# From RWKV scan to routing in one block: split fp32r products, norm factors applied later, one turning of h

**Profile.** How to read it: one execution, slowest core, us unless ns; L and a number is a source line. 1 busy time by engine, 2 the same in 40 slices (tenths; PEclk the granted TensorE clock), 3 DMA queues, 4 the chain that set the end, 5 groups by cost and what they waited for, 6 DMA issues and landing times. The chain is left out here.

```text
span 1714.3 us, 35168 instructions
## 1 busy us (share of the span) xinstructions
PE 1505.8 (88%) x15789; PEld 1226.4 (72%) x15789; DVE 573.8 (33%) x872; ACT 538.7 (31%) x732; POOL 152.0 (9%) x268
## 2 busy tenths in 40 slices
PE   3999999979999997999995889796597869999990
PEld 2999998879999987999994668685585723333330
DVE  5233234744666653444442110203202201111114
ACT  5455454215667661343432000103101311111111
POOL 1000001002101010000000000000000023333320
PEclk8999999989999998999997999998798679999995
DMA  4233333112333213000002314210132189999944
GB/s 146 75 87 86 87 87 82 37 31 76 91 87 95 84 52 100 4 10 4 4 4 106 127 50 147 98 49 0 31 137 81 53 321 412 394 397 391 348 159 164
DMA packets 147033, 205.39 MB, mean 120 GB/s; under 512 B 23729, under 2 KB 126858, under 8 KB 134346
## 3 DMA queue, kind: packets, MB, share of 16 engines
q1 hardware_dynamic: 130806, 183.23, 30.5%
q0 software_dynamic: 15776, 19.92, 3.4%
q10 hardware_dynamic: 308, 0.09, 0.0%
HBM read 242.53 MB, written 27.23 MB: 157 GB/s over the span
## 5 line engine op out<-in xcount | busy, mean ns | idle before, releaser
L333 PE MATMUL ps<-rounded,w_hi 128*128 128x272 f32 (+1 forms) x1200 | 351.7, 293 | 23.6 <-DVE w_lo L322 16.6
L334 PE MATMUL ps<-rounded,w_hi 128*128 128x272 f32 (+1 forms) x1200 | 349.6, 291 | 0.0
L335 PE MATMUL ps<-rounded,w_lo 128*128 128x272 f32 (+1 forms) x1200 | 348.7, 291 | 0.0
L333 PEld LDWEIGHTS ps<-rounded,w_hi 128*128 128x128 f32 (+1 forms) x1200 | 228.1, 190 | 30.9 <-issue 30.3
L335 PEld LDWEIGHTS ps<-rounded,w_lo 128*128 128x128 f32 (+1 forms) x1200 | 227.7, 190 | 0.3
L334 PEld LDWEIGHTS ps<-rounded,w_hi 128*128 128x128 f32 (+1 forms) x1200 | 227.2, 189 | 0.6
L251 PE MATMUL ps<-arena,ring 128*128 128x272 f32 x768 | 179.9, 396 | 18.3 <-DMA ring<-in_wo_x 9.2
L251 PEld LDWEIGHTS ps<-arena,ring 128*128 128x128 f32 x768 | 146.7, 191 | 51.1 <-DMA ring<-in_wo_x 9.3
L322 DVE TENSOR_TENSOR w_lo<-ring,w_hi 128x1024 fp32r<-128x1024 f32 (+1 forms) x75 | 90.7, 1214 | 182.2 <-ACT w_hi L317 182.2
L317 ACT CAST w_hi<-ring 128x1024 fp32r<-128x1024 f32 (+1 forms) x75 | 77.5, 1038 | 146.1 <-DMA ring<-in_w_in 146.1
L2141 PE MATMUL ps<-arena,lora 128*64 128x512 f32 x384 | 87.7, 598 | 1.5 <-ACT lora L2161 1.5
(11 more groups left out here) (377 smaller groups left out, 2048.3 us busy)
## 6 DMA issues: line engine op xcount, KB each, us to landing
ring<-in_w_in SPq DMA_DIRECT2D x74, 512.0 KB, 3.9
arena<-in_expert_w_gate SPq DMA_DIRECT2D x32, 1024.0 KB, 9.0
arena<-in_expert_w_up SPq DMA_DIRECT2D x32, 1024.0 KB, 11.2
arena<-in_expert_w_down SPq DMA_DIRECT2D x32, 1024.0 KB, 11.6
ring<-in_w_out SPq DMA_DIRECT2D x4, 1024.0 KB, 12.0
ring<-in_wk_x SPq DMA_DIRECT2D x4, 1024.0 KB, 5.2
ring<-in_wv_x SPq DMA_DIRECT2D x4, 1024.0 KB, 5.2
ring<-in_wq_x SPq DMA_DIRECT2D x4, 1024.0 KB, 5.3
```

The source lines that it names most:

```text
L333: pe.matmul(out, w_hi[j][:, k, 0:m], xh, start=(k == 0), stop=False)
L334: pe.matmul(out, w_hi[j][:, k, 0:m], xl, start=False, stop=False)
L335: mm = pe.matmul(out, w_lo[j][:, k, 0:m], xh, start=False, stop=(k == FT - 1))
```

**Old kernel.**

| what | value |
|---|---|
| time, median of 3 | 1720.13 us (1718.56 to 1721.49) |
| profiled execution: time / span | 1715.98 / 1714.3 us |
| PE busy | 1505.8 us (88%) |
| PE weight loads busy | 1226.4 us (72%) |
| DVE busy | 573.8 us (33%) |
| ACT busy | 538.7 us (31%) |
| mean granted clock of PE | 0.936 |
| w_out, wq, wo products (L251), PE busy | 179.9 us for 768 records |
| wk, wv products (L245), PE busy | 57.0 us for 256 records |
| split steps of the input projection (L333, L334, L335) | 1200 each |
| w_in loads | 512.0 KB each, 3.9 us to landing |

**Task.**

```
def trunk_layer(h, mem_k, mem_v, s_h, s_r, buf, lb, lp):
    m, s_h, s_r, buf = parallel_mixers(rmsnorm(h, lp['norm_mix_g']), s_h, s_r, buf, lb, lp)
    h = h + m @ lp['w_out']
    h = h + memory_cross_attention(rmsnorm(h, lp['norm_x_g']), mem_k, mem_v, lp['wq_x'], lp['wo_x'])
    h = h + hier_moe(rmsnorm(h, lp['norm_ffn_g']), lp)
    return h, s_h, s_r, buf

def rmsnorm(x, g):
    return x * lax.rsqrt(jnp.mean(x * x, axis=-1, keepdims=True) + NORM_EPS) * g

def memory_kv(mem, norm_g, wk, wv):
    m = rmsnorm(mem, norm_g)
    return (m @ wk), (m @ wv)            # both are outputs as well, reshaped to 4 heads

def memory_cross_attention(u, mem_k, mem_v, wq, wo):
    q = u @ wq
    attn = softmax(einsum('bthd,bmhd->bhtm', q, mem_k) * (X_HEAD_DIM ** -0.5))
    return einsum('bhtm,bmhd->bthd', attn, mem_v) @ wo
```

**Patch.** The blocks from the RWKV scan to the routing become one. The five square products (w_out, wk, wv, wq, wo) run as 40 units of 128 output features in split form (three fp32r matmuls a step), with weights in a ring of four raw tiles and three rounded ones; unit u + 3 is prepared while u runs. The first half of the first unit is issued in steps inside the last chunk of the scan. m is split chunk by chunk in the scan. The memory is normed on token rows and turned between products' units. h is no longer multiplied by its norm factor: for q and the logits the gain alone is applied (in h's split, and in the router's weights), and the factor of each token enters in the softmax's exponent and on the logits and the token rows. Squares of h are added as its tiles are made. Attention works with two buffers of each kind, with the next tiles' scores issued between. The logits are formed between the units of wo. h alone is turned to token rows, once, and the normed rows come from the same PSUM with a factor (the gain is applied in the experts' `keep_x`, which moves to DVE). Three experts instead of two are loaded before the experts' block. One counting semaphore (`routed`) replaces many of the routing's.

```diff
-        l_sp, l_pe, l_leave = linear([("add", I["w_out"][0], 0, 4, B5, H)])
-        out_units = used[0]
-        m_sp, m_rows_pe, m_leave = linear([("rows", I["wk_x"][0], 0, 4, mem_n, k_mem[0]), ("rows", I["wv_x"][0], 0, 4, mem_n, v_mem[0])])
-        m_act, m_pe, m_dve = norm_stage("mem", memT, mem_n, lambda f: col("norm_mem_g", f), MEM, mem_sq)
...
-        n_act, n_pe, n_dve = norm_stage("x", whole(H), whole(XN), lambda f: col("norm_x_g", f), N, sq_b, scaled=False)
-        l_sp, l_pe, l_leave = linear([("scaled", I["wq_x"][0], 0, 4, XN, B2)])
...
-        l_sp, l_pe, l_leave = linear([("add", I["wo_x"][0], 0, 4, B3, H)])
...
-        n_act, n_pe, n_dve = norm_stage("ffn", whole(H), whole(XN), lambda f: col("norm_ffn_g", f), N, sq_f)
...
+        def split_out_act(act, i):
+            act.wait_ge(S["r_chunk_done"], i + 1)
+            act.copy(rounded_x[B6][:, :, 1 + order_c[i] * CH:1 + (order_c[i] + 1) * CH], chunk(B5, i)).then_inc(S["r_out_hi"], 1)
+        def split_out_dve(dve, i):
+            cols = slice(1 + order_c[i] * CH, 1 + (order_c[i] + 1) * CH)
+            dve.wait_ge(S["r_out_hi"], i + 1)
+            dve.tensor_tensor(rounded_x[B5][:, :, cols], chunk(B5, i), rounded_x[B6][:, :, cols].bitcast(F32), ALU.subtract).then_inc(S["r_out_lo"], 1)
+        RAWS, HIS = 4, 3
...
+        dense = [(kind, f) for kind in "okvqw" for f in range(FT)]
+        ND = len(dense)
+        dense_w = {kind: I[name][0].rearrange("(k p) n -> p k n", p=P) for kind, name in
+                   (("o", "w_out"), ("k", "wk_x"), ("v", "wv_x"), ("q", "wq_x"), ("w", "wo_x"))}
+        dense_x = {"o": (rounded_x[B6], rounded_x[B5]), "k": (mem_hi, mem_lo), "v": (mem_hi, mem_lo),
+                   "q": (rounded_x[XN], rounded_x[B2]), "w": (rounded_x[XN], rounded_x[B2])}
+        U0 = {kind: dense.index((kind, 0)) for kind in "okvqw"}
...
+        def d_bank(u):
+            return 6 if u == 0 else 2 * ((u - 1) % 2)
...
+        def d_load(sp, u):
+            kind, f = dense[u]
+            if u >= RAWS:
+                sp.wait_ge(S["d_prod"], u - RAWS + 1)
+            sp.dma_start(d_raw[u % RAWS], dense_w[kind][:, :, f * P:(f + 1) * P]).then_inc(S[f"d_w{u % RAWS}"], 16)
+        def d_hi(act, u):
+            act.wait_ge(S[f"d_w{u % RAWS}"], 16 * (u // RAWS + 1))
+            if u >= HIS:
+                act.wait_ge(S["d_prod"], u - HIS + 1)
+            act.copy(d_high[u % HIS], d_raw[u % RAWS]).then_inc(S["d_hi"], 1)
+        def d_lo(dve, u):
+            dve.wait_ge(S["d_hi"], u + 1)
+            dve.tensor_tensor(d_low[u % RAWS], d_raw[u % RAWS], d_high[u % HIS].bitcast(F32), ALU.subtract).then_inc(S["d_lo"], 1)
+        def d_steps(pe, u, h, k0=0, k1=FT):
+            kind = dense[u][0]
+            xh, xl = dense_x[kind]
+            cols = slice(0, MEM) if kind in "kv" else slice(1 + h * HALF, 1 + (h + 1) * HALF)
+            out = ps[:, d_bank(u) + h, 0:cols.stop - cols.start]
+            hi, lo = d_high[u % HIS], d_low[u % RAWS]
+            for k in range(k0, k1):
+                pe.matmul(out, hi[:, k, :], xh[:, k, cols], start=(k == 0), stop=False)
+                pe.matmul(out, hi[:, k, :], xl[:, k, cols], start=False, stop=False)
+                mm = pe.matmul(out, lo[:, k, :], xh[:, k, cols], start=False, stop=(k == FT - 1))
             return mm
 
...
+        def d_unit(pe, u):
+            kind, f = dense[u]
+            pe.wait_ge(S["d_lo"], u + 1)
+            if u == 1:
+                pe.wait_ge(S["r_st0"], K)
+                pe.wait_ge(S["r_state_turned"], 2)
+            if u == 2:
+                pe.wait_ge(S["r_o"], K)
+                pe.wait_ge(S["r_u"], K)
+            if u >= 3:
+                wait_left(pe, u - 2)
+            if kind in "kv":
+                if (kind, f) == ("k", 0):
+                    pe.wait_ge(S["d_piece"], 4)
+                d_steps(pe, u, 0).then_inc(S["d_prod"], 1)
+                return
+            if (kind, f) == ("q", 0):
+                pe.wait_ge(S["xl"], FT)
+            d_steps(pe, u, 0)
+            d_steps(pe, u, 1).then_inc(S["d_prod"], 1)
+        def piece_bank(g):
+            return 4 + g % 3
+        def turn_piece(pe, g):
+            b = piece_bank(g)
+            if g >= 3:
+                pe.wait_ge(S["d_piece"], g - 2)
+            if g < 3:
+                pe.wait_ge(S["mem_scaled"], 2)
+                pe.wait_ge(S["r_state_turned"], 2)
+                pe.wait_ge(S["r_ln_var"], K)
+                pe.wait_ge(S["d_left_v"], 1)
+            if g == 4:
                 pe.wait_ge(S["cache_k_in"], 16)
...
+            if g < 8:
+                src = mem_tok if g < 4 else k_cache
+                for f in range(2):
                     for j in range(2):
...
+                        f0 = (2 * (g % 4) + f) * P
+                        mm = pe.transpose(bank[b][:, f * MEM + j * P:f * MEM + (j + 1) * P], src[:, j, f0:f0 + P], ident[:, :])
+            else:
+                f = g % FT
+                wait_left(pe, g)
+                src = kT[0][:, f, :] if g < 16 else vT[f % 2]
+                for j in range(2):
+                    mm = pe.transpose(bank[b][:, j * P:(j + 1) * P], src[:, j * P:(j + 1) * P], ident[:, :])
+            mm.then_inc(S["d_turned"], 1)
+        def mem_piece_act(act, g):
+            act.wait_ge(S["d_turned"], g + 1)
+            for f in range(2):
+                act.activation(mem_hi[:, 2 * g + f, :], bank[piece_bank(g)][:, f * MEM:(f + 1) * MEM], ACT.Copy,
+                               scale=col("norm_mem_g", 2 * g + f)).then_inc(S["mem_hi"], 1)
+        def piece_dve(dve, g):
+            dve.wait_ge(S["d_turned"], g + 1)
+            src = bank[piece_bank(g)]
+            if g < 4:
+                dve.wait_ge(S["mem_hi"], 2 * g + 2)
+                for f in range(2):
+                    last = dve.scalar_tensor_tensor(out=mem_lo[:, 2 * g + f, :], in0=src[:, f * MEM:(f + 1) * MEM], scalar=col("norm_mem_g", 2 * g + f),
+                                                    in1=mem_hi[:, 2 * g + f, :].bitcast(F32), op0=ALU.mult, op1=ALU.subtract)
+            elif g < 8:
+                last = dve.tensor_copy(kT[1][:, 2 * (g % 4):2 * (g % 4) + 2, :], src.rearrange("p (f n) -> p f n", f=2))
+            else:
+                f = g % FT
+                rows = k_rows if g < 16 else v_mem[0]
+                last = dve.tensor_copy(rows[:, :, f * P:(f + 1) * P], src[:, 0:MEM].rearrange("p (j n) -> p j n", j=2))
+            last.then_inc(S["d_piece"], 1)
+        pieces_after = {1: (0, 1, 2), 2: (3,), 4: (4, 5), 5: (6,), 6: (7,)}
+        pieces_after.update({u + 1: (u,) for u in range(U0["k"], U0["q"])})
...
+        def route_logits(pe, f):
+            pe.wait_ge(S["d_left_v"], FT + f + 1)
+            for h in range(2):
+                mm = pe.matmul(bank[6 + h][0:NR, 0:HALF], gw_route[:, f, :], arena[:, H + f, 1 + h * HALF:1 + (h + 1) * HALF],
+                               start=(f == 0), stop=(f == FT - 1))
+            return mm
...
+        def token_rstd(act, rs, b, name):
+            parts = [(rs[:, 0:TT - 1], bank[b][:, 0:TT - 1], eps_c), (rs[0:DEC, TT - 1:TT], bank[b][0:DEC, TT - 1:TT], eps_c[0:DEC])]
+            for dst, src, eps in parts:
+                act.activation(dst, src, ACT.Ln, scale=1.0 / D, bias=eps).then_inc(S[name + "_ln"], 1)
+            act.wait_ge(S[name + "_ln"], 2)
+            for dst, src, eps in parts:
+                act.activation(dst, dst, ACT.Exp, scale=-0.5).then_inc(S[name + "_rs"], 1)
+        def add_h(dve, u):
+            f = dense[u][1]
+            dve.wait_ge(S["d_prod"], u + 1)
+            dve.tensor_tensor(in_halves(arena[:, H + f, 1:1 + N]), in_halves(arena[:, H + f, 1:1 + N]), d_out(u), ALU.add).then_inc(S["d_left_v"], 1)
...
+        def att_exp(act, t):
+            m = tokens(t)
+            act.wait_ge(S["a_nmx"], t + 1)
+            if t >= 2:
+                act.wait_ge(S["a_turned"], t - 1)
+                act.wait_ge(S["a_p"], t - 1)
+            for h in range(XH):
+                act.activation(p_s[t % 2][0:m, h, :], scores_of(t)[:, h, :], ACT.Exp, scale=x_rs_s[0:m, t:t + 1], bias=nmx[t % 2][0:m, h:h + 1],
+                               accum_out=sm[t % 2][0:m, h:h + 1]).then_inc(S["a_exp"], 1)
...
+        def attention_pe(pe):
+            att_scores(pe, 0)
+            att_scores(pe, 1)
+            for t in range(TT):
+                att_turn(pe, t)
+                if t + 2 < TT:
+                    att_scores(pe, t + 2)
+                if t < TT - 1:
+                    att_out(pe, t)
...
+                if not nxt:
+                    pe.wait_ge(S["d_lo"], 1)
+                    pe.wait_ge(S["r_out_lo"], 6)
+                    pe.wait_ge(S["r_oc"], K - 1)
+                    d_steps(pe, 0, 0, 0, 2)
...
+                for u in range(RAWS, U0["w"] + RAWS):
+                    d_load(sp, u)
+                    if u == 10:
```

(149 more changed lines are left out.)

728 lines of the change are left out of this document (352 added, 376 removed).

**Predicted.** TensorE was taken to bound the stretch from the RWKV scan's end to the first expert product; terms of minus 47, 16, 52, 25 and 5, plus 5 for waits, gave minus 140: 1580 us, range 1552 to 1606.

**Outcome.** Faster: a run takes 9.1% less time than it did.

The kernel after takes 1563.24 us (median; 1562.41 to 1564.5) against 1719.35 us before in the same runs: 156.1 us less, a ratio of 0.9093 with a 95% interval from 0.9078 to 0.9109. The profiled executions have spans of 1562.8 and 1714.3 us, so their traces have 151.5 of the 156.1 us between them.

What follows compares the result with a forecast made beforehand.

Steps and rivals of the forecast that it cites:

- Products in split form: Five square products: split steps at 0.376 us bring their sum to 190 us against 237, minus 47.
- The start, from the scan's end to the first product: Gap between scan's end and first product: about 8 us expected instead of 23.7, minus 16.
- From the first product to the last: Between first and last product, besides products: 116 us become 50 for attention and 14 for small work, minus 52.
- Last product and tail: Tail from the last product's end to the first expert product: 77.7 us become about 53, minus 25.
- A third expert loaded ahead: Experts' block: loading a third expert ahead fills a slow start, minus 5 us.
- A loss of 5 us: Memory products: 5 us added for waits of their short units on weights.
- The way to slower that the forecast named: Long unbroken products push TensorE to 1.2 GHz, doubling roughly 250 us; kernel about 1830 us; held unlikely, slower overall 0.02.

**Why the prediction was right, and where its terms were off.**

The gain has no single large cause. In the kernel before, the stretch between the RWKV scan and the experts was one chain on TensorE, 456 us long, in which TensorE worked 356 us; it became 308 us long with 272 of work. Of the 148 us saved there 84 are work and 64 are idle time. What the parts are worth was priced by taking each alone out of the kernel after (1563.2 us): attention in strict order, one tile after the other, plus 43.7 us; plain fp32 products, plus 40.9; weights loaded and split only when the product before has ended, plus 34.3; the three together, plus 109.6. The norm's sums and passes put back before the logits cost 20.7 us more.

These prices are not shares of the 156.1 us gained, though the three together come to 70% of it. The plain products are the old form, but the strict order of attention is not: the kernel before already issued the next tile's scores ahead, and took 14.8 to 15.9 us a tile where the strict order takes 19.7. Nor did it wait for weights between all products, but only at two of them, 7.8 and 9.2 us. With the three parts out, attention up to the last product takes 89.9 us against 81.9 in the kernel before and 46.1 in the kernel after.

1. Products in split form, forecast minus 47: this held. A split step has three fp32r matmuls and takes 0.376 us, and a plain fp32 step of the same 272 columns 0.4545 us (50 us / 110 at a granted clock of 1.00). With plain products, and the splits on ACT and DVE left in, the new kernel lost 40.9 us. It didn't lose all 47, because its plain products ran at 0.99 of the clock, and those of the old kernel, with pauses between them, at 0.96: 128 steps at 0.4545 are 58.2 us, and the three wide products of the old kernel took 60.5, 59.0 and 60.4, together 5.3 us more than three times 58.2. By the Trainium skill, "FP8 and Floating Point Precision", TensorE Precision Notes, true fp32 takes four passes through the array; the trace agrees, with 454.5 ns against four times 272 columns at 2.4 GHz, 453.3 ns. The three fp32r matmuls are farther from that mark: 125.5 ns each (376.5 / 3), where 272 columns at 2.4 GHz are 113.3.

2. The start, from the scan's end to the first product, forecast minus 16: the first product starts after 5.8 us instead of 23.7, minus 17.9. This is read from the two traces; no run took the loading ahead of memory and weights out. What remains is the last chunk's output, which DVE has to split. What the forecast left out is that the eight steps of the first product put into the scan keep TensorE's clock up: the scan itself ends 2.7 us earlier (923.3 against 926.0), though it has more work. With the steps moved behind the scan the kernel took 7.0 us more, 3 of them the steps, and the scan ended at 926.5 us again.

3. From the first product to the last, forecast 293.8 to about 207: it became 198 (929.15 to 1127). The forecast took 178 us of the old stretch as products; its trace has 60.5 + 57.0 + 59.0, so 176.5, a slip of 1.5 us. Attention was forecast at 50 us and took 46.5, with the last tile's outputs (3.7) moved into the last product, so 50.2. The small work between products was forecast at 14 and is about 12. The rest of the miss is the 3 us of steps in the scan, which the sum had not taken off. How the overlap pays was understood only in half. It was priced as TensorE work plus a few us, which came true. But the old kernel was described as one tile after the other, while it had its next scores issued ahead; and in strict order the same attention takes 88.5 us, of which 12 more than in the overlapped form are TensorE's own work, at a granted clock of 0.77 instead of 0.93.

4. Last product and tail, forecast 138.1 to 101: it became 106.4 (1127 to 1233.4), the term that was too hopeful. The logits took 8.7 us and not 7, and the last tile's outputs, 3.7, came in. Behind these outputs the product waited 0.9 us, and its next 14 matmuls came at the lower level of the clock, about every 0.23 us (1134.73 to 1138.07), which cost some 1.5 more. The tail behind the logits took 42 us and not 46. That the norm left the path held: put back ahead of the logits, it cost 20.7 us.

5. A third expert loaded ahead, forecast minus 5: the part from the experts' first turning to the end went from 332.6 to 329.4 us, minus 3.3, with the gain's move to DVE in it. In the old trace TensorE waited there twice for an expert's up weights, 2.2 and 0.6 us, and in the new one it never does. This part wasn't run alone.

6. A loss of 5 us was allowed for TensorE waiting on the weights of the two memory products, whose units are short. It did not come. In the first four products TensorE was busy 150.1 of 151.5 us, at 3.1 us a memory unit with its turning.

The way to slower that the forecast named, a fall to the lower clock under the long unbroken run of products, didn't happen: the granted clock over the products is 0.98, and the mean rose from 0.936 to 0.955. The low figures stand in the stretches with pauses: 0.67 in the scan's last chunk without filling work, 0.77 in attention in strict order. The Trainium skill, "TensorE: Matmul & The Clock Gate", HAM oscillation, tells the same for a matmul kernel that waits on DMA; here the clock fell with waits on ACT and DVE as well, 5.5 us on DVE in each tile of attention.

In sum 140 was forecast and 156.1 measured, inside the range. The spans, 151.5, go into terms as 2.7 (the scan's earlier end) + 17.9 (start) + 95.9 (first product to last) + 31.7 (last product and tail) + 3.3 (experts). That is about 11.5 more than the forecast's 140: 9.1 more in the middle stretch, 2.7 in the scan, 1.9 at the start and the 5 allowed for weights, less 5.4 in the last product and tail and 1.7 in the experts' part. So misses of either sign met, and part of the closeness of the total is luck. The other 4.6 us come from the old kernel's profiled execution, which was faster than its median. With the three parts out, 47 us of the gain stay, and the traces show 44.0 of them: 17.9 at the start, 19.8 in the last product and the tail, close to the 20.7 that the norm cost there, 7.0 between the first product and the first scores, 3.8 in the scan and 3.5 in the experts' part, less the 8.0 by which attention was longer than in the old kernel. What makes up the 7.0 wasn't tried; in the old trace 13.8 us of sums over ones for two norms (3.7 and 10.1) lie there.

**What to carry to other kernels.**

Where one engine is the chain, add up its busy time and its idle time in the stretch first: here 84 of 148 us were work and 64 idle, and a change that had aimed at one of the two would have left half. Price an idle gap of TensorE above its length: four gaps of 24.8 us in all cost 34.3, and TensorE's work behind them took 10.3 us longer in the trace (6.6 in the first four products, 3.7 in the last), at a lower granted clock. Before a price is read as a share of a gain, compare the form put in with the old one: strictly serial attention took 19.7 us a tile, and the old kernel 14.8 to 15.9. A norm's factor that only scales can be applied behind the product, which takes its sums and passes off the path.

**What the runs showed of the hardware.**

- Work put into TensorE's gaps can make the work around it faster. With eight split steps in the scan's last 21 us the granted clock was 0.92 instead of 0.67, and four of the five groups of 32 matmuls of 64x64 took 1.10 to 1.15 us, where without the steps all five took 1.55 to 1.97. The fifth, behind steps that ran at the lower level, took 1.98.
- After a pause of about 6 us the split steps ran at 0.226 us a matmul instead of 0.1255 for the first few us (15 from 929.54 to 932.94, start to start, in the trace after).
- The three fp32r matmuls of a step, each with its own weight load, came every 125.5 ns, 11% above 272 columns at 2.4 GHz, while a plain fp32 one was within 0.3% of four times that.
